# A two-block transformer on one core: the seams of the sparse layers reordered

### What is the reference?

```python
def hybrid_layer(x, norm_g, w_in, ...):
    h = rmsnorm(x, norm_g)
    proj = h @ w_in                      # 48 blocks of 128 columns, 32 of them gates and merges
    ...
    o_nsa = nsa_mixer(nsa_q, nsa_kv, nsa_g, ...)
    o_pool = pool_mixer(pool_in, pool_w, pool_scale)
    o_conv = conv_mixer(c_x, c_b, c_c, conv_w)
    o_fox = fox_mixer(f_q, f_k, f_v, fox_f, fox_f_bias)
    for i, o in enumerate((o_nsa, o_pool, o_conv, o_fox)):
        branch = (o * silu(gates[:, :, i])) @ w_branch[i]
        term = sigmoid(merge[:, :, i]) * branch
        acc = term if acc is None else acc + term
    return x + acc @ w_out
```

### What was edited?

Of each sparse layer's blocks the first six, two more than before, are multiplied with the scaled residual and scaled by the norm on VectorE as they leave their banks; in layer 1 the first two blocks run interleaved over six of the eight input tiles, the sums for the norm come behind both, and the nine filler products (idle_products) go. The two new blocks' high weights are rounded at tiles 1 and 4 of H. At the end of the woven stretch one more block is split around the last transposes; ScalarE stores it raw before the gates' Silu and applies the sigmoid later. In the branch loop each of the four banks is signalled by itself, VectorE multiplies it and adds it at once, with a drain between each product and its sum, and the first output block takes the branches in the order 0, 2, 3, 1. The next layer's first two weights are rounded one block earlier, and the scaled residual is rounded ahead of the square.

```diff
@@ -244,7 +244,7 @@
         KS_LO, KW_LO = short("ks_lo", "score_parts", 0), short("kw_lo", "score_parts", 1)
         NQ_SUM, KS_SUM, KW_SUM, FL_LO, F_ROW = U[:, 0:2, :], U[:, 2, :], U[:, 3, :], U[:, 4, :], U[:, 6, :]
         FL_HI = short("gate_sum_hi", "u_region", 5)
-        VT = [RB[:, 6, :], RB[:, 7, :]]
+        VT, VT_FIRST = [RB[:, 6, :], RB[:, 7, :]], RB[:, 17, :]
         FQ_HI, FK_HI = ([short(f"f{n}_hi{i}", "work_region", o + i) for i in range(2)] for n, o in (("q", 5), ("k", 7)))
         FQ_LO, FK_LO = ([short(f"f{n}_lo{i}", "score_parts", o + i) for i in range(2)] for n, o in (("q", 2), ("k", 4)))
         FV = WB[:, 9:11, :]
...
@@ -550,6 +551,7 @@
 
 
         FILL = 32
+        BRANCHES = [(0, 2, 3, 1)] + [(0, 1, 2, 3)] * (KT - 1)
         GROUPS = [[("slc", 0), ("win", 0), ("fox", 0)], [("slc", 1), ("win", 1)], [("fox", 1), ("cmp", 0), ("cmp", 1)],
                   [("slc", 2), ("cmp", 2)], [("win", 2), ("cmp", 3)], [("fox", 2)], [("slc", 3)], [("win", 3)], [("fox", 3)]]
         SLOTS_TAKEN = [3, 2, 2, 2, 2, 1, 2, 1, 1]
...
@@ -902,39 +904,25 @@
                         mm = norm_terms(pe, k, k == 0, k == KT - 1, TT, SQ)
                     mm.then_inc(ms_ready, 1)
                 else:
-                    pe.wait_ge(w_lo[0], q0 + 1)
-                    for k in range(KT):
-                        pe.wait_ge(lo_ready, SL * L + S_L2 + S_T + (k + 1))
-                        if k == KT - 2:
-                            norm_sums(pe, L + 7, L + 6)
-                        scaled_terms(0, k)
-                    pe.wait_ge(w_lo[1], q0 + 1)
-                    for k in range(KT):
-                        if k == KT // 2:
-                            norm_spread(pe, L + 7)
-                        scaled_terms(1, k)
+                    for part in (range(0, KT - 2), range(KT - 2, KT)):
+                        for s in range(2):
+                            if part[0] == 0:
+                                pe.wait_ge(w_lo[s], q0 + 1)
+                            for k in part:
+                                pe.wait_ge(lo_ready, SL * L + S_L2 + S_T + (k + 1))
+                                scaled_terms(s, k)
+                    norm_sums(pe, L + 7, L + 6)
                 pe.wait_ge(w_lo[2], q0 + 1)
                 for k in range(KT):
-                    if L == 0 and k == KT // 2:
+                    if k == KT // 2:
                         norm_spread(pe, L + 7)
                     scaled_terms(2, k)
                 pe.wait_ge(w_lo[3], q0 + 1)
                 for k in range(KT):
                     scaled_terms(3, k)
-                if L:
-                    idle_products(pe, 9)
-                pe.wait_ge(evac_done[0], q0 + 1)
-                gemm(pe, q0 + 1, 0, H_HI, H_LO, T, SL * L + (S_L2 + S_H), own_bank=True)
-
-                pe.wait_ge(w_lo[1], q0 + 2)
-                pe.wait_ge(evac_done[1], q0 + 1)
-                (w_h, w_l) = W_MAIN[0][1], W_MAIN[1][1]
-                terms = ((w_h, H_HI), (w_h, H_LO), (w_l, H_HI))
-                for k in range(KT):
-                    for n, (w, h) in enumerate(terms):
-                        mm = pe.matmul(bank[1][:, :], w[:, k, :], h[:, k, :], start=(k == 0 and n == 0),
-                                       stop=(k == KT - 1 and n == 2))
-                mm.then_inc(mm_done[1], 1)
+                for s in range(2):
+                    pe.wait_ge(evac_done[s], q0 + 1)
+                    gemm(pe, q0 + 1, s, T_HI, T_LO, own_bank=True)
 
                 for s in range(4):
                     pe.wait_ge(evac_done[s], q0 + 1)
...
@@ -942,10 +930,10 @@
                     mm = pe.matmul(bank[(2, 3, 5)[i]][:, :], CON[:, C_SWAP:C_SWAP + P], RAW[:, i, :],
                                    start=True, stop=True)
                 mm.then_inc(sw_ready, 1)
-                turn_values(pe, q0 + 1, 0, L * 3, VT[0], bank[6])
-                gemm(pe, q0 + 1, 2, H_HI, H_LO)
-
-                pe.wait_ge(evac_done[1], q0 + 2)
+                turn_values(pe, q0 + 1, 0, L * 3, VT_FIRST, bank[6])
+                gemm(pe, q0 + 1, 2, H_HI, H_LO, T, SL * L + (S_L2 + S_H))
+
+                pe.wait_ge(fz_ready, L + 1)
                 for t in range(TT):
                     mm = pe.transpose(bank[4][:, t * P:(t + 1) * P], FZ[:, t * P:(t + 1) * P], ident)
                 mm.then_inc(g_turned, 1)
...
@@ -1050,20 +1038,17 @@
 
                 for n in range(FILL + 1):
                     b = NB if n == FILL else STARTS[n] if n in STARTS else None
-                    if n < FILL:
-                        if b is not None:
-                            score(b)
-                        gemm(pe, q0 + (5 + n // 4), n % 4, H_HI, H_LO, part=range(0, KT // 2))
+                    if b is not None and b < NB:
+                        score(b)
+                    gemm(pe, q0 + (5 + n // 4), n % 4, H_HI, H_LO, part=range(0, KT // 2))
                     if b:
                         turn(b - 1)
-                    if n < FILL:
-                        gemm(pe, q0 + (5 + n // 4), n % 4, H_HI, H_LO, part=range(KT // 2, KT))
+                    gemm(pe, q0 + (5 + n // 4), n % 4, H_HI, H_LO, part=range(KT // 2, KT))
                     if b:
                         values(b - 1)
 
-                for n in range(FILL, 40):
+                for n in range(FILL + 1, 40):
                     gemm(pe, q0 + (5 + n // 4), n % 4, H_HI, H_LO)
-                pe.wait_ge(evac_done[3], q0 + 15)
                 pe.wait_ge(lo_ready, SL * L + (S_L2 + S_OBR + KT))
                 for ob in range(KT):
                     s, quad = ob % 4, q0 + (15 + ob // 4)
...
@@ -1071,14 +1056,16 @@
 
                     bank_free(pe, quad, s)
                     w_h, w_l = W_MAIN[0][s % 2], W_MAIN[1][s % 2]
-                    for i in range(NBR):
+                    for n, i in enumerate(BRANCHES[ob]):
+                        if ob == 0 and i == 1:
+                            pe.wait_ge(evac_done[3], q0 + 15)
                         for k in (2 * i, 2 * i + 1):
                             to = bank[4 * (ob % 2) + i][:, :]
                             pe.matmul(to, w_h[:, k, :], OBR_HI[:, k, :], start=(k == 2 * i), stop=False)
                             pe.matmul(to, w_h[:, k, :], OBR_LO[:, k, :], start=False, stop=False)
                             mm = pe.matmul(to, w_l[:, k, :], OBR_HI[:, k, :], start=False,
                                            stop=(k == 2 * i + 1))
-                    mm.then_inc(mm_done[s], 1)
+                        mm.then_inc(mm_done[s] if n == NBR - 1 else branch_done, 1)
                 both(pe, q0 + 17, ACC_HI, ACC_LO, SL * L + (S_L2 + S_ACC))
             norm_sums(pe, 9, 8)
             idle_products(pe, 8)
...
@@ -1529,23 +1516,18 @@
                 act.dma_start(R[:, 24 * T:32 * T], cmp_w1[L]).then_inc(w1_in, 16)
                 next_weight_hi(q0, 3)
                 for k in range(KT):
-                    if L == 0 and k == 2:
-                        weight_hi(act, q0 + 1, 0)
+                    if k in (1, 4):
+                        weight_hi(act, q0 + 1, k // 4)
                     round_hi(act, stages + S_H, k, H_HI[:, k, :], H[:, k, :])
-                if L > 0:
-                    weight_hi(act, q0 + 1, 0)
-                weight_hi(act, q0 + 1, 1)
 
                 def store(quad, s, dst, scale=1.0):
                     ahead(act, quad, s)
                     copy_out(act, quad, s, dst, scale)
 
-                store(q0 + 1, 0, VT[0])
-
+                ahead(act, q0 + 1, 0)
                 ahead(act, q0 + 1, 1)
-                act.wait_ge(mm_done[1], q0 + 2)
-                act.activation(FZ, bank[1][:, :], ACT.Identity,
-                               bias=LVEC[:, L_FBIAS:L_FBIAS + 1]).then_inc(evac_done[1], 1)
+                act.wait_ge(evac_done[1], q0 + 2)
+                act.activation(FZ, FZ, ACT.Identity, bias=LVEC[:, L_FBIAS:L_FBIAS + 1]).then_inc(fz_ready, 1)
                 act.drain()
                 act.activation(FL, FZ, ACT.Abs)
                 act.drain()
...
@@ -1645,15 +1627,19 @@
                                 act.dma_start(LVEC[:, :], lvecs[L + 1]).then_inc(lvec_in, 16)
                         store(q0 + (5 + n // 4), n % 4, U[:, n, :] if n < 8 else ML[n // 4 - 2][:, n % 4, :])
                 act.drain()
+                store(q0 + (5 + FILL // 4), 0, ML[FILL // 4 - 2][:, 0, :])
                 for i in range(2):
                     act.activation(U_[:, 4 * i * T:4 * (i + 1) * T], U_[:, 4 * i * T:4 * (i + 1) * T],
                                    ACT.Silu).then_inc(silu_done, 1)
                 for n in range(FILL, 40):
                     s, quad = n % 4, q0 + (5 + n // 4)
-                    ahead(act, quad, s)
-                    act.wait_ge(mm_done[s], quad + 1)
-                    act.activation(ML[n // 4 - 2][:, s, :], bank[s % 2][:, :], ACT.Sigmoid).then_inc(evac_done[s], 1)
                     m = n - FILL
+                    if m:
```

(72 more changed lines are left out.)

### What does the profiler show before the change?

The page is one execution under the profiler, slowest core; times in us unless marked ns, Lnnn a source line. Parts: engine busy times, 40 slices in busy tenths (PEclk is TensorE's granted clock), DMA queues, the critical chain, the costliest instruction groups (busy, mean ns, idle before and its releaser), DMA issues.

```text
span 2187.8 us, 30762 instructions
## 1 busy us (share of the span) xinstructions
PE 2119.2 (97%) x11049; PEld 1737.2 (79%) x11049; DVE 1150.8 (53%) x2127; ACT 997.3 (46%) x1910; POOL 794.5 (36%) x347
## 2 busy tenths in 40 slices
PE   5999999999999999999999999999999999999998
PEld 4788888788888888888888788787777788787876
DVE  5799999474541456442525734232285644232374
ACT  5758787762343442222223434443723434344631
POOL 2511101444464134444443433333334333333342
PEclk9999999999999999999999999999999999999999
DMA  3211212233243122222222222222223222222221
GB/s 143 90 65 53 65 64 63 97 125 97 96 142 109 31 86 77 96 96 96 96 96 101 87 87 78 68 78 72 82 89 128 87 87 78 77 69 77 78 96 58
DMA packets 51731, 189.38 MB, mean 87 GB/s; under 512 B 6564, under 2 KB 7204, under 8 KB 51108
## 3 DMA queue, kind: packets, MB, share of 16 engines
q1 hardware_dynamic: 48096, 175.13, 24.2%
q10 hardware_dynamic: 2452, 6.96, 0.8%
q0 software_dynamic: 1072, 5.77, 0.7%
HBM read 185.74 MB, written 2.10 MB: 86 GB/s over the span
## 4 chain that ended last, share of the span: by engine, by line
PE 80%; DVE 9%; ACT 3%; DVEq 3%; issue 2%; POOL 2%; DMA 1%; ACTq 0%; SPq 0%; POOLq 0%
PE bank L352 22%; PE bank L354 21%; PE bank L353 21%; PE bank L1013 2%; PE bank L1046 2%; PE bank L1027 1%; DVE wide_region L2371 1%; POOL weight_lo L384 1%; ACT wide_region L1132 1%; DVE wide_region L2374 1%; PE bank L421 1%; PE bank L697 1%; PE bank L633 1%; PE bank L651 1%; PE bank L883 1%
## 5 line engine op out<-in xcount | busy, mean ns | idle before, releaser
L384 POOL TENSOR_TENSOR weight_lo<-weight_slots,weight_hi 128x1024 fp32r<-128x1024 f32 x265 | 647.6, 2444 | 965.1 <-ACT weight_hi L378 955.7
L378 ACT ACTIVATE weight_hi<-weight_slots 128x1024 fp32r<-128x1024 f32 x254 | 268.9, 1059 | 794.6 <-PE bank L354 710.4
L352 PE MATMUL bank<-h_hi,weight_hi 128*128 128x512 f32 x1144 | 458.5, 401 | 2.2 <-issue 1.0
L353 PE MATMUL bank<-h_lo,weight_hi 128*128 128x512 f32 x1144 | 446.0, 390 | 0.0
L354 PE MATMUL bank<-h_hi,weight_lo 128*128 128x512 f32 x1136 | 443.0, 390 | 0.0
L352 PEld LDWEIGHTS bank<-h_hi,weight_hi 128*128 128x128 f32 x1144 | 214.7, 188 | 58.0 <-issue 12.7
L354 PEld LDWEIGHTS bank<-h_hi,weight_lo 128*128 128x128 f32 x1136 | 213.3, 188 | 45.6
L353 PEld LDWEIGHTS bank<-h_lo,weight_hi 128*128 128x128 f32 x1144 | 215.1, 188 | 41.5 <-issue 0.5
L384 POOL TENSOR_TENSOR head_weight_lo<-weight_slots,head_weight_hi 128x1024 fp32r<-128x1024 f32 x28 | 67.3, 2407 | 280.2 <-DVE v_region L1826 133.1
L352 PE MATMUL bank<-h_hi,head_weight_hi 128*128 128x512 f32 x336 | 139.0, 414 | 5.8 <-DVE h_lo L401 3.4
L354 PE MATMUL bank<-h_hi,head_weight_lo 128*128 128x512 f32 x336 | 132.0, 393 | 0.0
(11 more groups left out here) (516 smaller groups left out, 4389.8 us busy)
## 6 DMA issues: line engine op xcount, KB each, us to landing
weight_slots<-weights SPq DMA_DIRECT2D x328, 512.0 KB, 3.5
wide_region<-cmp_w ACTq DMA_DIRECT2D x2, 2048.0 KB, 9.1
v_region<-ssm_bc POOLq DMA_DIRECT2D x8, 256.0 KB, 4.0
residual<-x_in POOLq DMA_DIRECT2D x1, 2048.0 KB, 9.3
out<-normed SPq DMA_DIRECT2D x4, 512.0 KB, 2.7
residual<-x_in SPq DMA_DIRECT2D x2, 512.0 KB, 5.3
residual<-x_in ACTq DMA_DIRECT2D x2, 512.0 KB, 9.9
v_region<-mem_in POOLq DMA_DIRECT2D x1, 1024.0 KB, 5.1
```

The lines of the kernel that those rows point to most:

```text
L352: pe.matmul(to, w_h[:, k, :], hi[:, k, 0:width], start=(k == 0), stop=False)
L353: pe.matmul(to, w_h[:, k, :], lo[:, k, 0:width], start=False, stop=False)
L378: act.activation(parts[0][s % 2], slot[s], ACT.Copy).then_inc(w_hi[s], 1)
L384: eng.tensor_tensor(parts[1][at], slot[s], parts[0][at].bitcast(F32), ALU.subtract).then_inc(w_lo[s], 1)
```

### What were the times without the change?

| what | value |
|---|---|
| median time (3 runs) | 2190.67 us |
| profiled execution, its own time | 2189.63 us |
| its span | 2187.8 us |
| TensorE busy | 2119.2 us, 97% |
| VectorE busy | 1150.8 us, 53% |
| ScalarE busy | 997.3 us, 46% |
| GpSimd busy | 794.5 us, 36% |
| mean granted TensorE clock | 0.996 |
| head of sparse layer 0: TensorE waits for low parts of H, at 1206.31, 1207.57 and 1208.83 us | 0.18, 0.30, 0.29 us |
| head of sparse layer 0: TensorE waits for a low weight, at 1212.30 us | 1.15 us |
| head of sparse layer 1: products begun from 1677.65 to 1680.21 us | 0.63 us each, 0.43 apart |
| the products before and after them | 0.40 us each, 0.23 apart |

### Faster or slower?

The kernel needs nearly the same time, 0.46% more.

The changed kernel takes 2201.84 us (median of five runs, 2197.98 to 2202.54) against 2190.67 us (five runs, 2189.99 to 2191.03): it is slower, by a ratio of 1.0046 with a 95% interval of 1.0035 to 1.0057 (the two medians alone give 1.0051). The profiled execution has a span of 2200.1 us against 2187.8.

The account below looks back on a forecast made before the run. The prediction took TensorE, busy for 97% of the span, to set the time. From 2190.7 us it took 14.6 us of savings and added 18 us lost in the branch loops: 2194 us, 80% range 2175 to 2201.

Parts of the forecast that it names:

- TensorE sets the time, so only waits can be saved: Whole kernel: TensorE is busy for 97% of the span, so only its waits and fillers can be saved.
- the 5.2 us that the prediction reckoned: Branch loop after the change: VectorE's alternating additions and products make about 5.2 us of work per output block.
- The branch loop gives back what the heads gain, 9 us per layer, because each of GpSimd's subtractions stops one addition for 1.1 to 2.4 us: Branch loops: over eight blocks the last low part is ready 9 us later per layer, 18 us in all.
- four products as lying under each subtraction: Branch loop before the change: four VectorE products with a bank run beside each 2.40 us GpSimd subtraction.
- Heads, moved filler block and reordered first branch gain 14.6 us in all: Sparse layers: heads save 7.5 us (layer 1) and 2.9 (layer 0), block and branch up to 1.6 and 3.4, less 0.8.
- moved filler block: The filler block the change moves: saves up to 1.6 us of TensorE's waits.
- reordered first branch: Branch order changed by the change: saves up to 3.4 us of TensorE's waits.
- a later weight: Charge against the savings of moved filler block and reordered first branch: 0.8 us for a weight that comes later.
- The wait of 2.6 us at the head of layer 1: Layer 1 head: earlier weights remove this wait and 1.7 us of half-clock products behind it (nine at 0.43 instead of 0.23).
- the likeliest case: Whole kernel: 14.6 us saved, 18 us lost in the branch loops, 2194 us.
- The chance of 0.37 for slower: Whole kernel: chances given were faster 0.36, same 0.27, slower 0.37.
- The strongest rival: Branch loops: additions slip between GpSimd's subtractions, both end waits go (4.1 us), time 2172 us; no chance of its own given.

### Why was the prediction nearly right, and where it was too mild?

**The main cause.** The change is slower because VectorE now adds up the four branches in single additions spread over the whole block, so that operations whose two inputs both lie in SBUF start early in GpSimd's 2.40 us subtraction and stand still until it ends. These are the additions and, as much, the subtractions that make the low part of each finished sum. Before the change only the one addition of 1024 columns per block met GpSimd, near its end: from the start of each stopped operation to the end of GpSimd's subtraction, layer 0's loop held 5.0 us in eight cases before the change and 13.5 us in nine after it (one of them of 0.1 us), 6.9 us of them in three low parts. The 8.6 us between them match the growth of the loop, 8.5 us. The branch loop grew from 49.97 us to 58.45 us in layer 0 and 58.91 us in layer 1. With the old sums put back and the rest of the change kept, the kernel took 2180.4 us instead of 2201.8; with the new sums alone in the kernel before, 2211.1 us instead of 2191.0. With the additions taking one operand from a bank, in the same number and order, it took 2175.8 us; with GpSimd's subtraction halved and VectorE's program untouched, 2187.6 us. The last two settle the mechanism: more operations and drains alone do not cost it. What share the additions and the low parts have was read from the trace; no run separates them, since a stopped addition also shifts the low part behind it.

The Trainium skill, in SBUF — State Buffer, section "Who interferes with whom", states that a VectorE instruction with two SBUF inputs contends with a GpSimd instruction that reads SBUF, and that what they share is an exclusive lock. The traces agree: an addition that started second ended 0.55 us behind GpSimd's end each time, and one with a bank operand took 0.69 us under it.

**"TensorE sets the time, so only waits can be saved": right outside the branch loop, and no longer right in it.** Before the change VectorE took 5.44 us per output block, as long as TensorE. Afterwards TensorE waited for it, 7.0 us in five waits for a bank and 8.6 us in two for the last low part. A block that GpSimd does not stop takes VectorE 5.46 us in the changed kernel (1621.35 to 1626.81), not the 5.2 us that the prediction reckoned, so none of the stops is made up later.

**"The branch loop gives back what the heads gain, 9 us per layer, because each of GpSimd's subtractions stops one addition for 1.1 to 2.4 us": right in size and cause, not in every operand.** It measured 8.5 and 8.9 us. Half of the stopped time fell on the subtractions for low parts, which the prediction did not name. It also read four products as lying under each subtraction of the kernel before; of their 2.47 us 1.80 did. This was the step that a look at busy shares would have missed, since VectorE is busy for 53% of the span.

**"Heads, moved filler block and reordered first branch gain 14.6 us in all": too high by 2.7 us.** Ahead of the first loop the kernel gained 4.2 us. From the first loop to the second it gained 5.5 us, and 7.7 us with the additions taking an operand from a bank, where no long wait lies ahead of that stretch. Two terms were too rosy. The moved filler block made a later weight cost 1.49 us per layer and not 0.4. Ahead of the rounding of that weight ScalarE runs a load of its activation table (1.28 us), two Silus (3.72 us) and two roundings (1.13 us); a second table load comes only behind it. The kernel before has the same two loads, so they are not new; the order around them is, and which part of it was priced too low was not tested. And 0.82 us without a releaser in the profile stayed at the head of layer 1, where the earlier weights had removed the wait of 2.6 us. ScalarE and GpSimd in the changed kernel around that block (the last row is TensorE's wait):

```profile
1545.67 1.28 ACT L1632 ACT_TABLE_LOAD   x1
1546.96 3.72 ACT L1632 ACTIVATE u_region<-u_region 128x2048 f32<-128x2048 f32 x2
...
1550.59 1.13 ACT L398 ACTIVATE obr_hi<-wide_region 128x512 fp32r<-128x512 f32 x2
1551.63 1.04 ACT L379 ACTIVATE weight_hi<-weight_slots 128x1024 fp32r<-128x1024 f32 x1
1552.69 1.28 ACT L1640 ACT_TABLE_LOAD   x1
1552.75 2.60 POOL L385 TENSOR_TENSOR weight_lo<-weight_slots,weight_hi 128x1024 fp32r<-128x1024 f32 x1 [5.10 <-ACT weight_hi L379]
...
1555.40 0.50 PE L353 MATMUL bank<-h_hi,weight_hi 128*128 128x512 f32 x1 [1.49 <-POOL weight_lo L385]
```

**What the sum left out.** The waits of 4.5 and 4.1 us for the last low part are followed by stretches at half clock, which took another 2.2 us ahead of the second loop (5.5 instead of 7.7 us gained) and 1.3 us at the end. Behind the waits of 2.07 us in the kernel before the clock had stayed at 1.00. The wait of 2.6 us at the head of layer 1 before the change had shown this cost, 1.7 us, and the prediction credited it when that wait went, but did not charge it to the new ones.

**What the change did not cause.** The profiled execution lost 3.2 us in the first block, whose code is unchanged. The same stretch took 1161.8 to 1167.4 us in the single profiled executions of the four variants and 1163.3 us in the kernel before, so it is not put down to the change. The granted clock accounts for the 3.2 us: in the three stretches of 20 us from 600 to 660 us its mean was 1.00, 1.00 and 0.91 in the kernel before and 0.97, 0.95 and 0.83 in the changed one. Why it falls more often there in some executions of the same code is open.

**The forecast.** 2194 us with a range of 2175 to 2201 was forecast. The median of 2201.84 us lies 0.8 us above the range, and 2190.67 us times the ratio of 1.0046 is 2200.7 us, inside it. The gain taken 2.7 us too high and 3.5 us at half clock account for most of what the likeliest case missed; the loops came out 0.6 us under their 18 us, and the rest lies in the first block. The chance of 0.37 for slower was low for a mechanism that lines of the trace before had shown. The strongest rival, that additions slip between GpSimd's subtractions, both waits for the last low part go and the time is 2172 us, failed doubly: even with the additions free of GpSimd the wait was 1.67 us per layer instead of 2.07, since in that kernel, with one drain more, a block takes VectorE 5.69 us and TensorE needs 5.44.

### What carries over to other kernels?

Work added as it comes saves latency only on an engine that has time to spare in that stage; where it already takes as long as the bottleneck (5.44 us of 5.44 here), whatever stops one of its operations goes straight onto the loop, however small the engine's share of the whole span. Before moving a VectorE operation with two SBUF inputs, look at what GpSimd runs at that moment: here operations with a bank operand ran under it at full speed and others stood still, also those that were not moved but followed the moved ones, and leaving the intermediate product in its bank was worth 26 us here. Measure a bundle of changes part by part: this one held a gain of about 10 us and a loss of 20.

### What did the runs show of the hardware?

- A VectorE addition of 128x512 with both inputs in SBUF takes 0.69 us alone and ends about 0.55 us behind a GpSimd subtraction that had started before it. Started 0.2 us behind GpSimd, it took 1.67 us under a subtraction of 1.29 us and 2.77 us under one of 2.40 us; the low part's subtraction took 2.89 us under one of 2.52 us. It works the other way too: GpSimd's subtraction, 2.40 us alone, took 2.52 us where it started 0.26 us before such an addition ended (1611.37) and 2.67 us where it started 0.41 us before (1595.06).
- A wait of about 2 us was followed by a stretch at 1.2 GHz in one layer and not in the other of the same execution (mean clock 0.89 and 1.00 in the kernel with the old sums; 0.85 and 1.00 behind the waits of 1.98 and 1.99 us inside the loops of the changed one), so the price of a short wait is not the same each time.
